# An encoder block on one core: order of the head projections, place of the q rotation, of the parameter loads and of the output weight splits

### What does this kernel compute?

```python
h = rmsnorm(concat(meta_tokens, x), norm1_g)      # (2064, 1024)
z = h @ w_in                                      # lru_x, lru_gate, q, k, v, g: 512 columns each
qh, kh, vh = rotary(heads(q), pos) * 128 ** -0.5, rotary(heads(k), pos), heads(v)
# retention in chunks of 128: scores inside a chunk, and states of the chunks before and after
scores = einsum('bhncd,bhnmd->bhncm', qc, kc) * intra_decay
o = scores @ vc + (qc * decay) @ state_fwd + (qc * decay) @ state_bwd
y_ret = rmsnorm_per_head(o) * ret_out_g * silu(g)
y_lru = rmsnorm((h_fwd + h_bwd) * gelu(lru_gate), lru_out_g)   # bidirectional gated recurrence on lru_x
hs = hs + concat(y_lru, y_ret) @ w_out            # then a mixture of 16 experts and a last norm
```

### What was edited?

The parts of `heads_and_recurrence` project k, q, v, g in this order. q is rotated by GpSimd in its own part, as k is, and stored rotated; the third block reads it so. Rotated k is loaded for its first use at the end of q's part. The twelve channel parameter loads, the `down` table and the first gate weights are loaded by ScalarE's DMA queue in the first block, during its second and third runs, into tiles that both blocks hold. In the third block the splits of the output weights 0 to 3 follow the first chunk's copies and tanh, and 4 to 7 its squares. A cut of the diff:

```diff
 
+                columns = [(io["conv_w"][k], par[:, :, k]) for k in range(CONV)]
+                columns += [(io["conv_b"], par[:, :, CONV]), (io["lru_out_g"], par[:, :, CONV + 1])]
+                for d in range(2):
+                    columns += [(io["lru_b_r"][d], par[:, :, CONV + 6 + 2 * d]), (io["lru_b_i"][d], par[:, :, CONV + 7 + 2 * d]), (io["lru_lambda"][d], lam[:, :, d])]
+                gates = [(w[d][x][64 * e:64 * e + 64, 64 * e:64 * e + 64], io[key][d, e]) for d in range(2) for x, key in enumerate(("lru_w_r", "lru_w_i")) for e in range(2)]
+
                 def slot(r, ct):
+                    if r == 1:
+                        if ct == 0:
+                            act.dma_start(down[:], io["c_down"]).then_inc(par_ld, 16)
+                            act.wait_ge(w0, 4)
+                        with nc.allow_non_contiguous_dma(reason="small parameters, channels on partitions"):
+                            for src, dst in columns[2 * ct:2 * ct + 2]:
+                                act.dma_start(dst, src.rearrange("(j p) -> p j", p=P)).then_inc(par_ld, 16)
+                    if r == 2:
+                        act.dma_start(gates[ct][0], gates[ct][1]).then_inc(w0, 16)
                     for t in turned_at(r, ct):
                         high(t)
                         if t + 2 < NT:
...
     DIRS = ("fwd", "bwd")
-    K_, V_, Q_, G_ = range(4)
...
         def stored_z(eng, j, n):
 
             b = n % R
-            stores = users[b] * max(j - 1, 0) + (n // R if j else 0)
-            wait(eng, z_st[b], 16 * stores)
-            if j == K_:
-                wait(eng, s["k2"], n - R + 1)
-            elif j == V_:
-                wait(eng, s["k2"], NT)
-                wait(eng, s["vb"], n - R + 1)
-            elif j == Q_ and n < R:
-                wait(eng, s["vb"], last_user[b] + 1)
+            if j < V_:
+                wait(eng, s["k2"], NT * j + n - R + 1 if n >= R else NT * (j - 1) + last_user[b] + 1)
+            else:
+                wait(eng, s["k2"], 2 * NT)
+                wait(eng, z_st[b], 16 * (users[b] * (j - V_) + n // R))
+                wait(eng, s["vb"], n - R + 1 if j == V_ else NT)
 
...
 
-                    if j != K_:
+                    if j in (V_, G_):
                         sp.dma_start(dr["zq"][COLUMN[j], tile(n)], zs[n % R][:]).then_inc(z_st[n % R], 16)
...
+                def store_q(n):
+                    wait(sp, s["k3"], NT + n + 1)
+                    sp.dma_start(dr["zq"][0, tile(n)], q_rot[n % 3][:]).then_inc(q_st[n % 3], 16)
+
+                def load_rope(i):
+                    wait(sp, s["k2"], i - 1)
+                    sp.dma_start(rope[i % 2][:], io["c_rope"][tile(i % NT)]).then_inc(rope_ld[i % 2], 16)
...
-                    if j == K_ and n + 1 < NT:
-                        load_rope(n + 1)
-                    if j == K_ and n >= 2:
-                        store_k(n - 2)
+                    if j < V_ and NT * j + n + 1 < 2 * NT:
+                        load_rope(NT * j + n + 1)
+                    if 3 <= NT * j + n < NT + 3:
+                        store_k(NT * j + n - 3)
+                    if NT + 3 <= NT * j + n < 2 * NT + 3:
+                        store_q(NT * j + n - NT - 3)
+                    if j == Q_ and n in (NT - 2, NT - 1):
+                        load_k(n - NT + 2)
                     if j == V_:
-                        if n < 2:
-                            store_k(NT - 2 + n)
                         if n == 0:
                             sp.dma_start(dr["back"][NT], state[0][:]).then_inc(b_st[0], 16)
-                        if n:
-                            load_k(n - 1)
-                        if n == NT - 1:
-                            load_k(n)
+                        if n + 2 < NT:
+                            load_k(n + 2)
                         if n >= 4:
                             store_state(n - 4)
-                    if j == Q_ and n < 4:
+                    if j == G_ and n < 4:
...
                 load_t(1)
-                with nc.allow_non_contiguous_dma(reason="small parameters, channels on partitions"):
-                    columns = [(io["conv_w"][k], par[:, :, k]) for k in range(CONV)]
-                    columns += [(io["conv_b"], par[:, :, CB]), (io["lru_out_g"], par[:, :, OG])]
-                    for d in range(2):
-                        columns += [(io["lru_b_r"][d], par[:, :, HB + 2 * d]), (io["lru_b_i"][d], par[:, :, HB + 2 * d + 1]),
-                                    (io["lru_lambda"][d], lam[:, :, d])]
-                    for src, dst in columns:
-                        sp.dma_start(dst, src.rearrange("(j p) -> p j", p=P)).then_inc(s["par"], 16)
-                sp.dma_start(down[:], io["c_down"]).then_inc(s["par"], 16)
                 load_rope(0)
-                sp.wait_ge(s["cst"], 10)
+                load_t(2)
+                sp.wait_ge(s["cst"], 6)
...
+                def turned(j, n):
+
+                    i, x = NT * j + n, (k_rot, q_rot)[j][n % 3]
+                    wait(pool, s["ev"], i + 1)
+                    wait(pool, rope_ld[i % 2], 16 * (i // 2 + 1))
+                    wait(pool, (k_st, q_st)[j][n % 3], 16 * (n // 3))
+                    wait(pool, s["k3"], i)
+                    rotary_cos(pool, zs[n % R][:], rope[i % 2][:], x[:], s["k1"])
+                    rotary_sin(pool, zs[n % R][:], rope[i % 2][:], k_tmp[:], s["k2"])
+                    wait(pool, s["k1"], i + 1)
+                    wait(pool, s["k2"], i + 1)
+                    pool.tensor_tensor(x[:], x[:], k_tmp[:], ALU.add).then_inc(s["k3"], 1)
...
+                for j in (K_, Q_):
+                    for n in range(NT):
+                        turned(j, n)
+                for n in range(NT):
+                    scanned(n)
...
                     project(j, n, first)
-                    if 0 <= NT * j + n - NT - 2 < NT:
-                        scan(NT * j + n - NT - 2)
+                    if 0 <= NT * (j - V_) + n - 2 < NT:
+                        scan(NT * (j - V_) + n - 2)
...
-                        pe.transpose(ps[QT][:, cols(h)], q_rot[:, cols(h)], ident[:])
+                        pe.transpose(ps[QT][:, cols(h)], qk[b][:, cols(h)], ident[:])
...
-                    if opening:
-                        weight(0)
-                        weight(1)
                     if lives(it, c, 4):
...
                         gate(it, c)
                         if opening:
-                            for k in range(2, 6):
+                            for k in range(4):
                                 weight(k)
                         squares(it, c)
                         if opening:
-                            for k in range(6, KC):
+                            for k in range(4, KC):
                                 weight(k)
                     if lives(it, c, 2):
                         take_h2(it, c - 2)
...
-                    if lives(it, c, -1):
-                        turn_positions(it, c + 1)
                     if lives(it, c, 0):
                         power(it, c, ss4, "rd", me4, r4, inv_hd, H, "y", ("m4", "e4", "p4"))
 
-                turn_positions(0, 0)
                 pool.wait_ge(s["tb"], 80)
...
```

More of the change, by code:

```diff
@@ L87, in banks, with project_first @@
         return [self.ctx.enter_context(self.nc.psum_tensor(f"{name}{i}", [P, 512], F32)) for i in range(n)]
-def project_first(nc, sem, io, dr, ident):
+def project_first(nc, sem, io, dr, ident, down, channels):
     RUNS = [(0, 3), (3, 7), (7, 11), (11, 14), (14, 17)]
@@ L131, in project_first @@
         w_ld = [sem(f"p1_w_ld{i}") for i in range(4)]
+        w, par, lam = channels
+        w0, par_ld = sem("p1_w0"), sem("p1_par_ld")
         g_ld, x_ld = sem("p1_g_ld"), [sem(f"p1_x_ld{b}") for b in range(3)]
@@ L212, in _ @@
                 pool.wait_ge(cst, 1)
+                for row in w:
+                    for t in row:
+                        pool.memset(t[:], 0.0).then_inc(w0, 1)
                 for t in range(NT):
@@ L264, in _ @@
                 take(len(RUNS) - 1, CT - 1)
+                act.wait_ge(par_ld, 16 * (CONV + 9))
+                act.wait_ge(w0, 4 + 128)
             @block.vector
@@ L366, in _, with heads_and_recurrence @@
                 slots(pe, slot)
-def heads_and_recurrence(nc, sem, io, dr, rstd_lru, down, finished):
+def heads_and_recurrence(nc, sem, io, dr, rstd_lru, down, channels, finished):
     W = [(0, P)] + [(P + i * 512, 512) for i in range(4)]
@@ L384, in heads_and_recurrence @@
     DIRS = ("fwd", "bwd")
-    K_, V_, Q_, G_ = range(4)
+    K_, Q_, V_, G_ = range(4)
     COLUMN = {Q_: 0, K_: 1, V_: 2, G_: 3}
@@ L401, in heads_and_recurrence @@
         vb, state = [mem.sb(f"p2_vb{b}", [P, HALF]) for b in range(2)], [mem.sb(f"p2_state{b}", [P, HALF]) for b in range(4)]
-        faded = mem.sb("p2_faded", [P, HALF])
-        w = [[mem.sb(f"p2_w{d}{x}", [P, P]) for x in range(2)] for d in range(2)]
```

(79 more changed lines are left out.)

### Where does the old version spend its time?

How to read it: one execution, slowest core, us unless ns; L and a number is a source line. 1 busy time by engine, 2 the same in 40 slices (tenths; PEclk the granted TensorE clock), 3 DMA queues, 4 the chain that set the end, 5 groups by cost and what they waited for, 6 DMA issues and landing times.

```text
span 2455.7 us, 39545 instructions
## 1 busy us (share of the span) xinstructions
PE 2238.3 (91%) x15677; PEld 2072.6 (84%) x15677; DVE 1230.2 (50%) x1428; ACT 904.4 (37%) x1067; POOL 950.8 (39%) x952
## 2 busy tenths in 40 slices
PE   5998888999994999993299999999999999999994
PEld 5887576877783888883299999999999999999994
DVE  5321253534243566555455555555555555556564
ACT  4211433425442222222044444444444444445443
POOL 1000493620004677653334323444224444236342
PEclk9999999999996999996599999999999999999997
DMA  7743667886756455544166766677666776668893
GB/s 240 224 130 121 226 231 266 272 298 215 245 197 235 134 179 180 180 149 151 42 188 196 206 192 187 206 207 203 196 184 193 207 204 199 195 185 282 264 291 107
DMA packets 357666, 491.83 MB, mean 200 GB/s; under 512 B 25447, under 2 KB 282557, under 8 KB 355536
## 3 DMA queue, kind: packets, MB, share of 16 engines
q1 hardware_dynamic: 339488, 428.36, 54.0%
q0 software_dynamic: 14736, 49.81, 8.6%
q10 hardware_dynamic: 3360, 12.58, 1.3%
HBM read 388.52 MB, written 102.19 MB: 200 GB/s over the span
## 4 chain that ended last, share of the span: by engine, by line
PE 45%; DMA 2%; issue 1%; POOL 1%; ACT 1%; DVE 1%; ACTq 0%; DVEq 0%; POOLq 0%
PE p_U L72 7%; PE p_G L72 7%; PE p_U L73 7%; PE p_U L74 7%; PE p_G L74 7%; PE p_G L73 7%; PE p_Y L1986 2%; PE p_X L1976 1%; DMA p_raw<-in_w_down 1%; PE p_X L1962 1%; ACT p_w_hi L1724 0%; DMA out<-p_prow,p_oidx 0%; DMA p_xf<-s_acc 0%; ACT p_junk L1749 0%; POOL s_acc L2116 0%
## 5 line engine op out<-in xcount | busy, mean ns | idle before, releaser
L1804 DVE TENSOR_TENSOR p_w_lo<-p_raw,p_w_hi 128x2048 fp32r<-128x2048 f32 x189 | 433.7, 2295 | 236.4 <-ACT p_w_hi L1724 236.4
L1724 ACT CAST p_w_hi<-p_raw 128x2048 fp32r<-128x2048 f32 x189 | 360.4, 1907 | 4.1 <-DMA p_raw<-in_w_down 4.1
L72 PE MATMUL p_G<-p_x_hi,p_w_hi 128*128 128x258 f32 x1024 | 292.1, 285 | 1.4 <-DVE p_x_lo L1808 1.4
L2046 POOL TENSOR_SCALAR p_hot<-lane,q_t 86x96 bf16<-86x96 f32 x366 | 293.0, 819 | 0.0
L72 PE MATMUL p_U<-p_x_hi,p_w_hi 128*128 128x258 f32 x1024 | 291.3, 284 | 0.0
L74 PE MATMUL p_G<-p_x_hi,p_w_lo 128*128 128x258 f32 x1024 | 289.8, 283 | 0.0
L73 PE MATMUL p_G<-p_x_lo,p_w_hi 128*128 128x258 f32 x1024 | 289.4, 283 | 0.0
L74 PE MATMUL p_U<-p_x_hi,p_w_lo 128*128 128x258 f32 x1024 | 288.8, 282 | 0.0
L73 PE MATMUL p_U<-p_x_lo,p_w_hi 128*128 128x258 f32 x1024 | 288.6, 282 | 0.0
L2116 POOL DMA_INDIRECT s_acc<-p_ys,p_idx x45 | 75.2, 1670 | 473.1 <-DVE p_ys L1877 463.6
L72 PE MATMUL p_ps<-p_w_hi,p_t_hi 128*128 128x512 f32 x544 | 226.7, 417 | 30.0 <-DMA p_t_lo<-s_ht 17.5
(11 more groups left out here) (308 smaller groups left out, 5311.2 us busy)
## 6 DMA issues: line engine op xcount, KB each, us to landing
p_raw<-in_w_gate SPq DMA_DIRECT2D x64, 1024.0 KB, 5.1
p_raw<-in_w_up SPq DMA_DIRECT2D x64, 1024.0 KB, 5.2
p_raw<-in_w_down SPq DMA_DIRECT2D x64, 1024.0 KB, 6.6
p_t_hi<-s_ht SPq DMA_DIRECT2D x68, 512.0 KB, 3.6
p_t_lo<-s_ht SPq DMA_DIRECT2D x68, 512.0 KB, 5.5
s_zq<-p_zs SPq DMA_DIRECT2D x51, 256.0 KB, 5.6
s_ht<-p_t_hi SPq DMA_DIRECT2D x17, 512.0 KB, 5.5
s_ht<-p_t_lo SPq DMA_DIRECT2D x17, 512.0 KB, 6.3
```

The lines of the kernel that those rows point to most:

```text
L72: pe.matmul(out, a_hi, b_hi, start=start, stop=False)
L1724: act.copy(w_hi[i % 3][:], raw[:, i % 4]).then_inc(s["w_hi"], 1)
L1804: dve.tensor_tensor(w_lo[i % 3][:], raw[:, i % 4], f(w_hi[i % 3][:]), ALU.subtract).then_inc(s["w_lo"], 1)
L2046: pool.tensor_scalar(hot[:, m, :], lane[:, 0:SG], q_t[:, at_, m % 3:m % 3 + 1], None, ALU.is_equal).then_inc(s["hot"], 1)
```

### What were the times without the change?

| | before |
|---|---|
| median of 3 runs (lowest, highest) | 2460.86 us (2456.28, 2461.23) |
| profiled execution: its time, span | 2457.51 us, 2455.7 us |
| mean granted TensorE clock | 0.953 |
| TensorE busy, whole span | 2238.3 us, 91% |
| first block, 0 to 240 us: PE, ACT busy | 204.60, 58.98 us |
| 290 to 440 us (k to v): PE busy, granted clock | 132.20 of 150 us, 0.94 |
| 600 to 770 us (end of the second block, start of the third): PE busy, clock | 148.92 of 170 us, 0.92 |
| 770 to 930 us: PE busy, clock | 146.89 of 160 us, 0.93 |
| 930 to 1100 us (third block): PE, POOL busy, clock | 170.00, 117.21 of 170 us, 1.00 |
| starts of successive L72 to L74 matmuls from 260.55 to 265.24, and from 266.4 on | 0.43 us apart, 0.23 us apart |

### What did the forecast say?

TensorE was taken to bound all three stages touched, so its pauses at seams count; 10 + 18 + 9 - 1 = 36 us off, hence 2425 us, range 2412 to 2438.

### Faster or slower?

The edit cost 0.77% of the run time.

The changed kernel takes 2475.89 us (median of 4 runs, 2473.45 to 2480.74), against 2458.57 us for the kernel before, measured beside it. The ratio is 1.0077, 95% interval 1.0061 to 1.0093: it is slower by some 17 us, where 36 us less had been forecast.

A forecast was written before the change was run, and what follows sets the result against it.

The forecast's parts named there:

- the seam between k and v: Where v follows k: the 9.6 us reload wait and 6.3 us tile wait both go, about 18 us off.
- The start of the second block: Parameter loads moved away, third activation tile issued some 13 us earlier, 9.26 us idle gone; about 10 us off.
- The start of the third block: TensorE's 17.55 us wait for rotated q loses 4 us, its 9.34 us wait for ScalarE vanishes; 9 us counted.
- The run of the third block: Rest of the third stage: TensorE is fully busy, so the rotation that GpSimd loses there buys nothing.
- The first block: First stage: twelve scattered loads issued by ScalarE, idle three quarters of it; 1 us allowed as cost.
- the strongest danger: First stage: issues take 3.65 us or more, ScalarE evicts late, TensorE stalls 45 us, kernel near 2470 us; slower: 0.03.

### Why was the prediction wrong?

**The main cause.** The change makes the sync engine's queue stop at new places, and behind each stands the load of an activation tile that TensorE needs. There are two, of about equal size. First, in v's part the reload of rotated k is placed two tiles ahead, but its buffer comes free with a matmul that TensorE issues one slot (one tile's work) later; the queue stood there 86.5 us in 13 waits. With the reload back at its old distance and nothing else undone, the kernel took 2459.93 us instead of 2475.89; with only that new distance put into the kernel before, it went from 2457.91 to 2476.13 us. Second, q's part now has rotation on GpSimd, and the load of the rotation table, with two buffers, waits for it. With the reload mended and q rotated in the third block as before, the time was 2441.63 us, 18 us less than with q rotated early (16 when each is taken against the kernel before, measured beside it). That the rotation costs this through the table load shows with the reload mended, q rotated early and four table buffers: q's part fell from 135.3 to 119.4 us, against 115.5 with q rotated late, and the kernel to 2434.67 us. Each of the two stops by itself costs about what the kernel lost on the whole; the gains of the change pay for the other.

**The failed step** is the one on the seam between k and v: with q between them "both waits go", the 9.6 us for the first reload of k and the 6.3 us for an activation tile, worth 18 us with the slow stretches behind them. It failed twice.

It misread the second wait. The 6.35 us end at 352.56 us, inside k's part, 39 us before the wait for the reload begins (391.80 us). The tile was sent at 346.42 us, right behind a table load that had waited for GpSimd's rotation until 345.56 us. The new order does not touch that: k's part waited 5.56 and 4.43 us for activation tiles after the change, and q's part, rotated now, another 6.04 and 4.88. The first wait did go. With the new order, the reload mended and q rotated late, the three parts behind k's took 360.2 us instead of 371.0: the order alone is worth some 11 us, of the 18.

And it looked only at the seams and at the waits that the change takes away, not at those that it writes into the same in-order queue, in the middle of the parts: there TensorE waited for activation tiles 10.0 us in k's part, 10.9 in q's and 16.2 in v's. The net of the second and third part was a loss of 28 us (q's part 131.7 us against 112.35 us for an unrotated part, v's part 147.9 against 138.9 us). With the reload mended, v's part took 126.6 us, 12.3 us under the 138.9 us it took directly behind k.

**The start of the second block** was forecast at 10 us and gave 6.6. The third activation tile came in time, the 9.26 us pause went, and that tile was evicted 11.6 us earlier (256.84 instead of 268.44). But TensorE then waited 3.95 us at the first gate matmul for VectorE's convolution. This was ready 5 us earlier than before (260.7 instead of 265.7 us), having started only when its input landed at 249.95 us, and TensorE was now earlier still. The sum put back 1.5 us for such a wait, in the wrong place and too little. At the tenth tile the kernel was 6.6 us ahead (eviction at 315.77 instead of 322.32 us). By the end of k's part 1.6 us were left: k's rotation fell behind while VectorE ran its scans, the table load held the sync queue, and TensorE, now earlier, waited 5.56 and 4.43 us where before it had waited 1.47 and 6.35. With four table buffers k's part ended at 359.02 us, 17 us ahead of the kernel before; this holds the 6.6 us and the waits that the kernel before had there itself.

**The start of the third block** was forecast at 9 us and brought 3.4 (from the last eviction to the first residual add, 48.1 us instead of 51.5). Scores are indeed computed at once, without the 9.34 us wait for ScalarE. TensorE then waits 7.34 us for the values that GpSimd scales. GpSimd waits there for VectorE's first operation on the tables, and this for the last of the constant tables, landed at about 796 us, 23.2 us after the last eviction. TensorE's wait for these values in the changed kernel, and the VectorE operation behind it:

```profile
795.98 0.43 DVE L1389 TENSOR_SCALAR t_og<-t_og 128x512 f32<-128x512 f32 x1 [15.73 <-DMA t_wr<-in_w_router]
...
797.96 2.08 PE L1089 MATMUL p_ps<-p_vf,p_qk 128*128 128x128 f32 x8 [7.34 <-POOL p_vf L1415]
```

Moving the weight splits had no measurable part in the 3.4 us: with the reload of k mended the start took 47.8 us, and 47.6 with the splits put back as well. Nor is the gain firm: in the kernel with four table buffers, whose third block is the same, the last constant table landed 26.8 us after the last eviction, and the start took 51.7 us, as in the kernel before. Of the 9 us up to 3.9 came, and in one kernel nothing.

**The run of the third block** was forecast to gain nothing, since TensorE was busy throughout; it became 3.3 us shorter. How much of that is the rotation taken from GpSimd was not separated cleanly: with the rotation there and the rest as changed it was 315.2 us, without it 313.1 to 315.0 in four kernels.

**The first block** was given 1 us, and as the strongest danger 45 us for the scattered parameter loads issued by ScalarE. Neither came: the first matmul of the second block stood at 237.37 us instead of 237.56. The 3.65 us taken for the price of one such issue was the worst of twelve; in the kernel before the seven scattered loads behind it took 0.51 us each on the sync queue. The forecast had the danger in the wrong place: it asked what the moved loads do to ScalarE, not what the new waits do to the sync queue.

On GpSimd beside VectorE, the Trainium skill ("SBUF — State Buffer", section "Who interferes with whom") says that a VectorE instruction with two SBUF inputs contends with a GpSimd instruction that reads SBUF. The trace agrees: GpSimd's multiplication takes 5.44 us beside the scans, which read two tensors, and 1.26 us at the fastest.

### What carries over to other kernels?

Before moving a transfer earlier in an engine's queue, ask which instruction frees its buffer and in which slot that instruction is issued; if that slot comes later than the issue, the queue stops, and everything behind it is late, however small the transfer. In the trace this shows in the queue's own waits: a healthy sync queue waits for the buffer of the load that the bottleneck needs next, and where the bottleneck starves, a long wait for anything else, 86.5 us in 13 times here, is the first thing to look at. Before a wait is put down to a seam, look at when it ends: the one of 6.35 us ended 39 us before the wait that it was taken to follow from, and told of a stop at the table load that the change was about to repeat in q's part. A wait that a change removes is only worth what the next wait behind it leaves; list the waits that the change adds along with those that it takes away.

### What did the runs show of the hardware?

GpSimd's 128x512 tensor_tensor takes 1.26 us with VectorE idle, some 3.3 us beside VectorE's elementwise operations on two tensors, and 5.44 us beside its two scans of 128x2064 (10.95 us together). A rotation of three such operations takes 3.8 us at best, inside the 5.44 us of a tile's projection (evictions at 304.60 and 310.04 us); the one beside the scans took from 316.60 to 330.67 us, 14.1 us.

Two table buffers more, 768 bytes of each partition apiece, were worth 25 us (2459.93 to 2434.67 us), the largest single effect measured here.

A pause of TensorE costs more than its length. Behind that of 5.56 us the granted clock was 0.50 from 332.2 to 335.3 us (1.2 GHz), with matmuls 0.43 us apart, and from 336 us on 1.00 (2.4 GHz), 0.23 us apart; behind one of 2.73 us it was 0.50 as well (612.5 to 615.5 us). In v's part after the change TensorE waited 16.2 us for activation tiles. With the reload of k mended 0.9 us of that was left, and the part was shorter by 21.2 us; TensorE's busy time in it fell from 131.7 to 125.8 us for as many matmuls.
